# Attention stage of an encoder block: query and key projections spread over the score blocks

### Which function is being tuned?

```python
proj = u @ w_in[l]
conv_a, conv_gate, q, k, v, gate_logits = jnp.split(proj, split_idx, axis=-1)
...
scores = jnp.einsum('bcnqhd,bcnkhd->bchnqk', qb, kb).astype(jnp.float32) * (Dh ** -0.5)
scores = scores - slopes.astype(jnp.float32)[:, None, None, None] * dist
scores = jnp.where(valid, scores, MASK_VALUE)
lse = jax.nn.logsumexp(scores, axis=-1)
probs = jnp.exp(scores - lse[..., None])
out = jnp.einsum('bchnqk,bcnkhd->bcnqhd', probs.astype(v.dtype), vb)
...
mix_w = jax.nn.softmax(jnp.stack(lses, axis=0), axis=0)
attn = jnp.sum(mix_w[..., None] * jnp.stack(outs, axis=0).astype(jnp.float32), axis=0)
```

### Which lines change?

The projections of the next group are cut into 32 halves of four matmuls and issued among the blocks of the present group, about one after each block's scores; only the first group's projections still come as a burst. The evictions and the decay tables follow them into the block loops of ScalarE and VectorE. All groups form one sequence of blocks, in the order g = 2, 1, 0 for each head pair, and the values stay two blocks behind across the ends of groups. Scores use two pairs of banks in place of three, with two banks kept for the projections; there are four `pT` buffers in place of three. Normalisation sits inside the last group of every head pair, with both heads in one Ln and one Exp. The diff, cut to its core (`evict_q`, `evict_k` and `tables` hold the operations of the old `proj` on ScalarE and VectorE):

```diff
-        SEQ = [(p, g) for p in range(3) for g in range(3)] + [(3, 2), (3, 1), (3, 0)]
+
+
+        SEQ = [(p, g) for p in range(4) for g in (2, 1, 0)]
...
+        NBLK = B0[NSEQ]
+        WHERE = [(n, i) for n in range(NSEQ) for i in range(B0[n + 1] - B0[n])]
+        BLOCK = [cb for n in range(NSEQ) for cb in blocks_of(n)]
+        PT = 4
+
+        def halves(n, i):
+
+            if n + 1 == NSEQ:
+                return []
+            last = B0[n + 1] - B0[n] - 3
+            return list(range(32 * min(i, last) // last, 32 * min(i + 1, last) // last))
...
-            pT = [sb(st, "pT%d" % i, [128, 512], BF16) for i in range(3)]
-            rl = sb(st, "rl", [128, 512], F32)
-            rq = [sb(st, "rq%d" % i, [64, 512], F32) for i in range(2)]
+            pT = [sb(st, "pT%d" % i, [128, 512], BF16) for i in range(PT)]
+            rl = sb(st, "rl", [128, 2, 512], F32)
+            rq = sb(st, "rq", [64, 2, 512], F32)
...
-                def proj(n):
+                def proj(n, half):
                     b = n % 2
-                    e.wait_ge(at_wq[b], 16 * (n // 2 + 1))
-                    e.wait_ge(at_wk[b], 16 * (n // 2 + 1))
-                    if n >= 2:
-                        e.wait_ge(at_exp, B0[n - 1])
-                    for t in range(8):
-                        if 8 * n + t >= 1:
-                            e.wait_ge(at_q, 8 * n + t)
-                        mm(e, bank(0), [(wq[b][:, kc, :], uT[:, kc, tok(t)]) for kc in range(8)]).then_inc(at_qmm, 1)
-                        if 8 * n + t >= 1:
-                            e.wait_ge(at_k, 8 * n + t)
-                        mm(e, bank(1), [(wk[b][:, kc, :], uT[:, kc, tok(t)]) for kc in range(8)]).then_inc(at_kmm, 1)
-
-                def scores(n, i):
-                    p, g = SEQ[n]
-                    r, L = GROUPS[g]
+                    t, k, h = half // 4, half // 2 % 2, half % 2
+                    if half == 0:
+                        e.wait_ge(at_wq[b], 16 * (n // 2 + 1))
+                        e.wait_ge(at_wk[b], 16 * (n // 2 + 1))
+                    if h == 0 and 8 * n + t >= 1:
+                        e.wait_ge(at_k if k else at_q, 8 * n + t)
+                    w = wk[b] if k else wq[b]
+                    for kc in range(4 * h, 4 * h + 4):
+                        ins = e.matmul(bank(k), lhsT=w[:, kc, :], rhs=uT[:, kc, tok(t)], start=(kc == 0), stop=(kc == 7))
+                    if h == 1:
+                        ins.then_inc(at_kmm if k else at_qmm, 1)
+
+                def scores(gi):
+                    n, i = WHERE[gi]
+                    r, L = GROUPS[SEQ[n][1]]
                     b = n % 2
-                    gi = B0[n] + i
-                    c, kb = blocks_of(n)[i]
-                    s0 = 2 * (gi % 3)
-                    if gi >= 3:
-                        e.wait_ge(at_exp, gi - 2)
-                    if g == 2:
+                    c, kb = BLOCK[gi]
+                    s0 = 2 + 2 * (gi % 2)
+                    if i == 0:
+                        e.wait_ge(at_q, 8 * (n + 1))
+                        e.wait_ge(at_k, 8 * (n + 1))
+                    if gi >= 2:
+                        e.wait_ge(at_exp, gi - 1)
...
-                proj(0)
-                for n in range(NSEQ):
-                    if n + 1 < NSEQ:
-                        proj(n + 1)
-                    e.wait_ge(at_q, 8 * min(n + 2, NSEQ))
-                    e.wait_ge(at_k, 8 * min(n + 2, NSEQ))
-                    nblk = B0[n + 1] - B0[n]
-                    for i in range(nblk + LAG):
-                        if i < nblk:
-                            scores(n, i)
-                        if i >= LAG:
-                            values(n, i - LAG)
+                for half in range(32):
+                    proj(0, half)
+                for gi in range(NBLK + LAG):
+                    if gi < NBLK:
+                        scores(gi)
+                        n, i = WHERE[gi]
+                        for half in halves(n, i):
+                            proj(n + 1, half)
+                    if gi >= LAG:
+                        values(gi - LAG)
...
-                def norm(p, t, osum_ops):
-                    for h in range(2):
-                        u = 16 * p + 2 * t + h
-                        e.wait_ge(at_osum, osum_ops)
-                        if u >= 1:
-                            e.wait_ge(at_inv, u)
-                        e.activation(out=rl[64:128, :], in_=osum[64:128, h, tok(t)], func=AF.Ln).then_inc(at_log, 1)
-                        e.wait_ge(at_log, u + 1)
-                        if u >= 2:
-                            e.wait_ge(at_at, u - 1)
...
-                        if p_norm is not None:
-                            norm(p_norm, t, 48 * (p_norm + 1))
...
+                def norm(n, t):
+                    u = 8 * (n // 3) + t
+                    e.wait_ge(at_osum, 16 * n + 2 * (t + 1))
+                    if u >= 1:
+                        e.wait_ge(at_inv, u)
+                    e.activation(out=rl[64:128, :, :], in_=osum[64:128, :, tok(t)], func=AF.Ln).then_inc(at_log, 1)
+                    e.wait_ge(at_log, u + 1)
+                    if u >= 1:
+                        e.wait_ge(at_at, 2 * u)
+                    e.activation(out=rq[:], in_=rl[64:128, :, :], func=AF.Exp, scale=-1.0).then_inc(at_inv, 1)
+
+                for k in range(4):
+                    tables(0, k)
+                for t in range(8):
+                    evict_q(0, t)
+                for gi in range(NBLK + LAG + 1):
+                    if gi < NBLK:
+                        n, i = WHERE[gi]
+                        exps(gi)
+                        for half in halves(n, i):
+                            if half % 4 == 1:
+                                evict_q(n + 1, half // 4)
+                        if n + 1 < NSEQ and 4 <= i < 8:
+                            tables(n + 1, i - 4)
+                    if gi >= LAG + 1:
+                        n, kb = WHERE[gi - LAG - 1]
+                        if SEQ[n][1] == 0 and kb >= 4 and kb % 4 == 0:
+                            norm(n, kb // 4 - 1)
...
+                def norm(n, t):
+                    u = 8 * (n // 3) + t
+                    e.wait_ge(at_inv, u + 1)
+                    if t == 0 and n >= 3:
+                        e.wait_ge(at_out, 16 * (n // 3))
+                    for h in range(2):
+                        tt(e, at[64 * h:64 * h + 64, tok(t)], osum[0:64, h, tok(t)], rq[:, h, :], ALU.mult).then_inc(at_at, 1)
+
+                for k in range(4):
+                    tables(0, k)
+                for t in range(8):
+                    evict_k(0, t)
+                for gi in range(NBLK + LAG + 2):
+                    if gi < NBLK:
+                        decay(gi)
+                    if gi >= LAG + 2:
+                        n, kb = WHERE[gi - LAG - 2]
+                        if SEQ[n][1] == 0 and kb >= 4 and kb % 4 == 0:
+                            norm(n, kb // 4 - 1)
+                    if LAG <= gi < NBLK + LAG:
+                        collect(gi - LAG)
+                    if gi < NBLK:
+                        n, i = WHERE[gi]
+                        for half in halves(n, i):
+                            if half % 4 == 3:
+                                evict_k(n + 1, half // 4)
+                        if n + 1 < NSEQ and 4 <= i < 8:
+                            tables(n + 1, i - 4)
```

More of the change, by code:

```diff
@@ new lines, in proj @@
+                    if h == 0 and 8 * n + t >= 1:
[8 more added lines that the diff above has]
+                    r, L = GROUPS[SEQ[n][1]]
+                    b = n % 2
+                    c, kb = BLOCK[gi]
[5 more added lines that the diff above has]
+                        e.wait_ge(at_exp, gi - 1)
+                    if SEQ[n][1] == 2:
@@ L718, in scores, with values @@
                     ins.then_inc(at_qk, 1)
-                def values(n, i):
-                    p, g = SEQ[n]
+                def values(gi):
+                    n, i = WHERE[gi]
+                    g = SEQ[n][1]
                     r, L = GROUPS[g]
                     b, nb = n % 2, L // 128
-                    gi = B0[n] + i
-                    c, kb = blocks_of(n)[i]
-                    pt = pT[gi % 3]
+                    c, kb = BLOCK[gi]
+                    pt = pT[gi % PT]
                     if i == 0:
@@ L773, in att_act @@
-            def att_act(e):
-                def norm(p, t, osum_ops):
-                    for h in range(2):
-                        u = 16 * p + 2 * t + h
-                        e.wait_ge(at_osum, osum_ops)
-                        if u >= 1:
-                            e.wait_ge(at_inv, u)
-                        e.activation(out=rl[64:128, :], in_=osum[64:128, h, tok(t)], func=AF.Ln).then_inc(at_log, 1)
-                        e.wait_ge(at_log, u + 1)
-                        if u >= 2:
-                            e.wait_ge(at_at, u - 1)
```

(103 more changed lines are left out.)

### What does the profiler show before the change?

The page is one execution under the profiler, slowest core; times in us unless marked ns, Lnnn a source line. Parts: engine busy times, 40 slices in busy tenths (PEclk is TensorE's granted clock), DMA queues, the critical chain, the costliest instruction groups (busy, mean ns, idle before and its releaser), DMA issues. The chain is left out here.

```text
span 3439.4 us, 45170 instructions; the slowest of 8 cores (3418.6 to 3439.4 us)
## 1 busy us (share of the span) xinstructions
PE 3086.9 (90%) x14824; PEld 1388.7 (40%) x14824; DVE 1755.7 (51%) x2562; ACT 1003.1 (29%) x1682; POOL 397.7 (12%) x301
## 2 busy tenths in 40 slices
PE   3999999979999798989898479979999999998999
PEld 2444444434444344343433234434444444443444
DVE  5666666642222144756555524456666666663222
ACT  5111111123333233636454522212222222221111
POOL 4000000053524200000000023320000000000000
PEclk9999999989999888677687589999999999999999
DMA  6312000021211221121121065435111111124553
GB/s 204 58 36 56 19 19 19 13 82 48 87 55 64 49 34 24 37 32 38 20 31 25 20 168 168 155 116 104 37 50 44 39 55 38 45 73 149 190 178 132
DMA packets 203008, 241.39 MB, mean 70 GB/s; under 512 B 108448, under 2 KB 159776, under 8 KB 197408
## 3 DMA queue, kind: packets, MB, share of 16 engines
q1 hardware_dynamic: 187088, 198.13, 18.8%
q0 software_dynamic: 15696, 40.38, 7.1%
HBM read 188.47 MB, written 90.37 MB: 81 GB/s over the span
## 5 line engine op out<-in xcount | busy, mean ns | idle before, releaser
L43 DVE SCALAR_TENSOR_TENSOR ps<-t_z,t_vecs,ps 128x512 f32<-128x512 bf16 x448 | 336.6, 754 | 97.4 <-PE ps L34 57.3
L34 PE MATMUL ps<-t_uT,t_wua 128*128 128x512 bf16 x1408 | 335.6, 382 | 12.0 <-DMA t_wuv<-w_uv 7.3
L34 PE MATMUL ps<-t_z,t_dg 128*128 128x512 bf16 x1536 | 340.0, 379 | 0.0
L34 PE MATMUL ps<-t_uT,t_wuv 128*128 128x512 bf16 x1408 | 333.3, 380 | 0.0
L34 PE MATMUL ps<-t_wd,t_actt 128*128 128x512 bf16 x1408 | 305.8, 380 | 13.7 <-DMA t_actt<-act_scr 13.7
L819 ACT ACTIVATE t_pT<-ps 128x512 bf16<-128x512 f32 (+1 forms) x404 | 225.9, 573 | 155.3 <-PE ps L716 153.8
L1285 ACT ACTIVATE t_sa<-ps,t_vecs 128x512 f32<-128x512 f32 x176 | 120.9, 687 | 426.4 <-DVE ps L43 426.4
L1307 DVE CAST t_uv<-ps 128x512 bf16<-128x512 f32 x176 | 122.2, 695 | 221.7 <-PE ps L34 221.7
L34 PEld LDWEIGHTS ps<-t_z,t_dg 128*128 128x128 bf16 x1536 | 149.1, 97 | 183.0 <-issue 1.9
L34 PEld LDWEIGHTS ps<-t_wd,t_actt 128*128 128x128 bf16 x1408 | 138.1, 98 | 181.4 <-issue 16.5
L34 PEld LDWEIGHTS ps<-t_uT,t_wua 128*128 128x128 bf16 x1408 | 138.1, 98 | 180.2 <-issue 20.1
(11 more groups left out here) (129 smaller groups left out, 4107.4 us busy)
## 6 DMA issues: line engine op xcount, KB each, us to landing
t_xt<-x SPq DMA_DIRECT2D x64, 512.0 KB, 4.7
act_scr<-t_ab SPq DMA_DIRECT2D x22, 1024.0 KB, 3.9
t_actt<-act_scr SPq DMA_DIRECT2D x14, 1408.0 KB, 11.3
h_scr<-t_hT SPq DMA_DIRECT2D x32, 512.0 KB, 5.0
t_ht<-h_scr SPq DMA_DIRECT2D x32, 512.0 KB, 3.9
out<-t_ot SPq DMA_DIRECT2D x32, 512.0 KB, 3.2
v_scr<-t_vt SPq DMA_DIRECT2D x32, 390.0 KB, 2.5
y_scr<-t_yb SPq DMA_DIRECT2D x8, 1024.0 KB, 4.1
```

What stands on the lines that cost most here:

```text
L34: ins = e.matmul(out, lhsT=l, rhs=r, start=(i == 0), stop=(i == last))
L43: return e.scalar_tensor_tensor(out=out, in0=in0, scalar=scalar, in1=in1, op0=op0, op1=op1)
```

### What were the times without the change?

| | before |
|---|---|
| median time | 3441.87 us |
| profiled execution, its time | 3441.1 us |
| its span on the slowest core (core 5) | 3439.4 us |
| TensorE matmul busy | 3086.9 us (90%) |
| VectorE busy | 1755.7 us (51%) |
| ScalarE busy | 1003.1 us (29%) |
| mean granted TensorE clock | 0.916 |

### What did the forecast say?

It took TensorE at full clock (41 us a group) as the bound, VectorE a near second (37 us); gains of 136, 30 and 7 us made 173, less 15 for waits, giving about 3284 us, between 3255 and 3345.

### Did it help?

The kernel now needs 4.1% less time.

The change makes the kernel faster: the ratio to the kernel before is 0.959, with a 95% interval of 0.9548 to 0.9631. The two executions behind it took 3297.28 and 3302.84 us, those of before 3440.64 and 3441.87 us: about 141 us less. In some executions, the profiled one of the changed kernel (3521.06 us) among them, the cores of one die ran at a lower granted clock than those of the other, so times here are medians of the other executions, and rows are from core 5, for the changed kernel on its undisturbed die (span 3282.8 us).

A forecast was written before the change was run, and what follows sets the result against it.

The forecast's parts named there:

- spread matmuls keep TensorE at 1.00: Attention blocks: four projection matmuls in each block keep TensorE dense and the granted clock near 1.00, not 0.50.
- a block's own matmuls cost 0.43 us at full clock: Attention blocks: at clock 1.00 a block's own matmuls take half of 0.86 us, 0.43 us.
- a group 41 us of TensorE: Group of three: 27 us of projections plus 14.5 us of block matmuls on TensorE make 41 us.
- 45 us for such a group: Eight groups without normalisation: each goes from 62 to about 45 us, together minus 136 us.
- a burst took 27 us before: Projection bursts before the change: 128 matmuls of 0.208 us at clock 1.00 make 27 us a group.
- groups with normalisation take 52 us: Three groups with normalisation inside: each goes to about 52 us, together minus 30 us.
- 48 us of work: VectorE in a group with normalisation: 37 us plus 16 x 0.68 us make 48 us.
- the last group falls from 51 to 44 us: Last group, without projections: from 51 to about 44 us with normalisation no longer in lockstep, minus 7 us.
- The reserve of 15 us for waits: Whole sum: 15 us off the gain for waits between almost equally loaded engines and only two score buffers.
- The 173 us of gain: Attention stage: summed gain of 136, 30 and 7 us over its groups, before the 15 us for waits.
- the forecast of 158: Whole kernel: the forecast gain in us, 173 less 15 for waits, giving about 3284 us.
- The rival: Attention groups: gaps hold clock at 0.50, 82 us a group, 20 more in eleven, about 3660 us; slower over 2%: 0.05.

### Why was the prediction right, and where its sum was off?

The prediction said 3284 us, between 3255 and 3345; the kernel took 3297 and 3303 us.

The main cause of the gain, as measured, is that two stretches with different limits were laid over each other. Before, the projections came as a burst of 29 us per group in which TensorE ran at a granted clock of 1.00 but for the first microseconds, and VectorE, where there was no normalisation, was busy about 2 of 10 us; then came about 30 us of blocks at a clock of 0.50, with some 3 us for the changes between the two. After, a group without normalisation takes 45 to 48 us for both, in place of 62.5. With the projections put back into a burst, and all else as changed, the kernel took 3491.25 us, 1.0148 of before: the spreading is the whole gain, and without it the other parts cost 50 us.

The prediction read the granted clock as the heart of it: spread matmuls keep TensorE at 1.00, so the blocks' own matmuls cost half. The clock did rise: 1.00 in the window from 1270 to 1280 us, where the blocks before had 0.50. TensorE did become the limit, busy 46.89 of 49 us in such a group. But the clock alone is worth little. With the burst kept and one spare matmul per block to hold the clock up, the ordinary blocks ran mostly at 1.00 and the kernel still took 3462.83 us, 28 less than the burst alone; over the eight groups without normalisation that is 16 of the 108 us that the spreading gives. In those blocks VectorE was busy 20.56 of 22 us: with the clock up, its decay and sum set their pace. Spread out, they run under the projections. The overlap alone, at half clock, was not tried; by an estimate it would not have paid, since at half clock the projections alone would need 55 us of TensorE a group, twice the 27.6 that 128 of them take at full clock, and the blocks' matmuls come on top. So the gain needs both, and spreading the projections is what brings both.

The Trainium skill (TensorE: Matmul & The Clock Gate, Part 1: The HAM clock gate) describes TensorE as throttled by default, with activity releasing the throttle. The traces agree: the clock is 0.50 in the blocks before and in the last group after, where the block matmuls stand alone, and 1.00 once projections stand among them. The Trainium skill (Trainium Kernel Development and Optimization, Performance Expectations) also warns that matmul busy time is a bad metric of the distance to the best rate. The trace agrees: in the window from 1260 to 1270 us before, TensorE shows as 94% busy at half clock.

Point by point:

- That a block's own matmuls cost 0.43 us at full clock, and a group 41 us of TensorE: too little. The trace gives 1.40 us a block with 0.87 for its four projection matmuls, so 0.53 for its own, where such a block, if TensorE did not wait in it, took 0.87 at half clock: 0.61 of it, not half. With 33.7 blocks and 32 sets of four that makes 46 us a group in the changed kernel. Halving a busy time was the wrong step; which part of a block does not shrink with the clock was not tested. The forecast went on with 45 us for such a group, 4 more than its own 41 and without a reason; that this came near the measured 45 to 48 is partly luck.
- That a burst took 27 us before: it took 29. The forecast divided 10 us by the 48 matmuls that a window shows, and a window also counts those that its edges cut; one takes 0.216 us at full clock, and the burst began below it (0.86 from 1280 to 1290 us).
- That groups with normalisation take 52 us, where VectorE has 48 us of work: 54.5 us measured, and for another reason. VectorE is busy 36 of the 54 us; its sums take 0.69 us there, not the average of 1.01 that was counted. What sets them is the serial way from Ln and Exp on ScalarE through the late exponential, the decay and the product to the sum: cutting Ln and Exp to an eighth of their columns gave 46.7 to 48.3 us, cutting the product to an eighth 49.5 to 49.6. Putting the sum ahead of the product on VectorE alone mostly moved the waits (ratio to before 0.9579, for 0.959). Before, normalisation ran inside the projection burst and cost about half a microsecond a group; among the blocks it costs some 6 us, a price of the change.
- That the last group falls from 51 to 44 us, as it is no longer in lockstep: from 54.0 to 52.4 us. It is the same chain, at a clock of 0.50; with Ln and Exp cut to an eighth it took 41.9 us.
- The reserve of 15 us for waits covered part of these misses: eight groups short by about 2.6 us, three by 2.5 and the last by 8 make some 37 us. The 173 us of gain less 37 are 136, close to the 141 measured; the forecast of 158 was 17 too many.
- The rival, gaps that hold the clock at 0.50 and 20 us more per group, did not come true where projections stand among the blocks.

Open: how long an ordinary block takes at full clock without a spare matmul wasn't tried, nor spread projections at half clock, nor why the clock fell in the normalisation groups of the kernel with spare matmuls.

### What carries over to other kernels?

When one stretch of a loop loads one engine and the next stretch another, add up each engine's busy time over both, TensorE's at the clock that it will then have: the larger sum, not the present length, is what interleaving can reach, and the profile's windows give most of it. Here that is 46 us of TensorE beside 37 of VectorE, in a group that took 62.5 us in sequence and 45 to 48 interleaved. Look separately at serial work that hops between engines, like a normalisation inside a pipelined loop: here neither ScalarE nor VectorE was full, reordering one engine mostly moved the wait, and shortening either link helped. Ask also what a burst was hiding before you dissolve it. Don't turn a half clock into a halved time without asking which engine sets the pace of that stretch.

### What did the runs show of the hardware that was not expected?

One unused matmul of 512 columns per block held the granted clock at 1.00 in stretches that otherwise ran at 0.50, while the groups around them took 54 to 60 us in place of 56 to 63. A block's own matmuls took 0.87 us at a clock of 0.50 and 0.53 at 1.00, not half. VectorE's sums depend on the spacing of what they write: in the changed kernel, where groups run g = 2, 1, 0, the copy that starts a head pair writes every 16th element of `osum` and takes 1020 ns on average (766 before, when most of them wrote neighbours and took 684); the sums of g = 0, which write neighbours, take 0.69 us, those of g = 1, which write every fourth element, 1.10. Copies and sums together cost what they did before: 65.3 + 114.0 = 179 us, then 48.9 + 128.9 = 178.
